# One decoder layer on eight cores: at most three weight loads in flight on SyncE's queue

### What does this kernel compute?

```python
def hybrid_layer(x, k_past, v_past, conv_state, ssm_state, p):
    h = rmsnorm(x, p['norm1_w'])
    q, k, v, z, xbc, dt, ga, gb = split(h @ p['w_in'])
    attn = stick_breaking_attention(rmsnorm(q), [k_past, rmsnorm(k)], [v_past, v], p['sb_bias'], past)
    xs, Bm, Cm = split(silu(causal_conv(xbc, conv_state)))
    y, ssm_new = ssd_chunked(xs, softplus(dt + p['dt_bias']), A, Bm, Cm, ssm_state)
    y = rmsnorm((y + p['d_skip'] * xs) * silu(z))
    merged = sigmoid(ga) * (attn @ p['w_pa']) + sigmoid(gb) * (y @ p['w_pb'])
    x = x + merged @ p['w_out']
    h2 = rmsnorm(x, p['norm2_w'])
    return x + (silu(h2 @ p['w_gate']) * (h2 @ p['w_up'])) @ p['w_down'], ...
```

### What does the change do?

SyncE now waits, ahead of the issue of piece p, until piece p - 3 has landed; so at most three of its loads are in flight. The wait for the home stays as it was. The first three pieces and the four loads of x ahead of them are issued as before, and no other engine's program changes.

```diff
 RAW = 12
 RING = 2
+AHEAD = 3
 LEAD = 3
@@
             for i in range(4):
                 sp.dma_start(x_in[:, 2 * i:2 * i + 2, :], x_t[:, 2 * i:2 * i + 2, :]).then_inc(sem(f"x_in{i}"), 16)
             for p in range(NP):
+                if p >= AHEAD:
+                    wait_piece(sp, p - AHEAD)
                 wait_home(sp, p)
                 sp.dma_start(weight(p), weights[p]).then_inc(sem(f"home_in{home_of[p][0]}"), 16)
             store_rows(sp, 0)
```

### What did one profiled run look like?

How to read it: one execution, slowest core, us unless ns; L and a number is a source line. 1 busy time by engine, 2 the same in 40 slices (tenths; PEclk the granted TensorE clock), 3 DMA queues, 4 the chain that set the end, 5 groups by cost and what they waited for, 6 DMA issues and landing times.

```text
span 486.7 us, 12561 instructions; the slowest of 8 cores (481.2 to 486.7 us)
## 1 busy us (share of the span) xinstructions
PE 457.8 (94%) x5463; PEld 347.0 (71%) x5463; DVE 206.2 (42%) x363; ACT 138.5 (28%) x287; POOL 80.2 (16%) x153
## 2 busy tenths in 40 slices
PE   3699989999999999999999989999998899998896
PEld 3478878898799766778778778555756566776453
DVE  0562157858785455644567473623301100102000
ACT  3643455545356356211242220300300300001000
POOL 2110010340302431100344030400600000000000
PEclk9999999999999998999998989899999999999899
DMA  8959972222431651037422634799999999999931
GB/s 210 250 186 333 313 244 88 88 88 88 156 112 45 208 182 43 29 134 222 160 61 96 193 108 161 224 323 300 266 301 342 331 311 318 331 329 310 328 121 26
DMA packets 27430, 96.83 MB, mean 199 GB/s; under 512 B 3664, under 2 KB 4240, under 8 KB 27120
## 3 DMA queue, kind: packets, MB, share of 16 engines
q1 hardware_dynamic: 24672, 89.32, 56.9%
q0 software_dynamic: 1888, 5.96, 4.7%
q10 hardware_dynamic: 816, 0.76, 0.6%
HBM read 93.41 MB, written 2.61 MB: 197 GB/s over the span
## 4 chain that ended last, share of the span: by engine, by line
PE 91%; DVE 4%; issue 2%; ACT 2%; DMA 1%; DVEq 0%; ACTq 0%
PE product_bank L905 40%; PE product_bank L847 10%; PE product_bank L848 9%; PE product_bank L850 9%; PE spare_bank L1163 3%; PE spare_bank L837 2%; PE spare_bank L1184 2%; PE spare_bank L1151 2%; PE spare_bank L1017 2%; PE spare_bank L1000 2%; PE spare_bank L1175 1%; DMA x_in<-x_t 1%; DVE x_in L1600 1%; DVE x_hl L1609 1%; PE spare_bank L1205 1%
## 5 line engine op out<-in xcount | busy, mean ns | idle before, releaser
L847 PE MATMUL product_bank<-x_hl,w_hi 128*128 128x260 f32 x384 | 106.3, 297 | 5.0 <-DVE x_hl L1609 4.8
L848 PE MATMUL product_bank<-x_hl,w_hi 128*128 128x260 f32 x384 | 102.3, 287 | 0.0
L847 PEld LDWEIGHTS product_bank<-x_hl,w_hi 128*128 128x128 f32 x384 | 74.6, 194 | 13.1 <-issue 10.2
L850 PE MATMUL product_bank<-x_hl,w_lo 128*128 128x260 f32 x384 | 78.8, 287 | 0.0
L848 PEld LDWEIGHTS product_bank<-x_hl,w_hi 128*128 128x128 f32 x384 | 74.3, 194 | 1.0 <-issue 1.0
L905 PE MATMUL product_bank<-w_raw,x_own_t 128*32 128x256 f32 (+1 forms) x1152 | 64.2, 376 | 0.0
L850 PEld LDWEIGHTS product_bank<-x_hl,w_lo 128*128 128x128 f32 x384 | 60.5, 193 | 0.0
L1587 DVE TENSOR_TENSOR w_lo<-w_raw,w_hi 128x1024 fp32r<-128x1024 f32 x24 | 29.9, 1245 | 63.0 <-ACT w_hi L1254 63.0
L905 PEld LDWEIGHTS product_bank<-w_raw,x_own_t 128*32 128x32 f32 x1152 | 35.4, 113 | 25.4 <-issue 7.8
L1748 DVE SCALAR_TENSOR_TENSOR conv_acc<-conv_src,par,conv_acc 128x523 f32<-128x523 f32 x60 | 48.7, 811 | 2.1
L1254 ACT ACTIVATE w_hi<-w_raw 128x1024 fp32r<-128x1024 f32 x24 | 25.4, 1060 | 29.4 <-PE product_bank L850 21.3
(11 more groups left out here) (276 smaller groups left out, 710.1 us busy)
## 6 DMA issues: line engine op xcount, KB each, us to landing
w_raw<-weights SPq DMA_DIRECT2D x108, 512.0 KB, 7.5
mixer_room<-weights SPq DMA_DIRECT2D x21, 512.0 KB, 19.5
w_after<-weights SPq DMA_DIRECT2D x16, 512.0 KB, 19.2
w_in_x<-weights SPq DMA_DIRECT2D x9, 512.0 KB, 20.2
x_in<-weights SPq DMA_DIRECT2D x6, 512.0 KB, 19.4
x_in<-x_t SPq DMA_DIRECT2D x4, 520.0 KB, 8.6
b_t<-weights SPq DMA_DIRECT2D x3, 512.0 KB, 18.8
conv_acc<-weights SPq DMA_DIRECT2D x3, 512.0 KB, 18.4
```

The costliest lines, as they stand in the source:

```text
L847: pe.matmul(out, w[0], x_hl[:, k, 0, cols], start=start, stop=False)
L848: pe.matmul(out, w[0], x_hl[:, k, 1, cols], start=False, stop=False)
L850: mm = pe.matmul(out, w[1], x_hl[:, k, 0, h * HALF:(h + 1) * HALF], start=False, stop=stop)
```

### How fast was the old version?

| | us |
|---|---|
| median of 3 runs | 488.32 (486.14 to 489.98) |
| the profiled execution | 488.44 |
| its span on the slowest core | 486.7 |
| spans of the 8 cores | 481.2 to 486.7 |
| mean granted TensorE clock of the cores | 0.975 to 0.986 |

### What was predicted before the run?

TensorE was taken to bound the kernel to about 310 us, then full DMA engines with TensorE nearly full to 465 us. Both stretches summed to 0 us, perhaps a microsecond either way: 489.0 us, range 483 to 501 us.

### Faster or slower?

New time over old: 1.0266, so slower.

| | before | with at most three loads in flight |
|---|---|---|
| median of 6 runs | 488.84 us | 502.22 us |
| ratio | | 1.0266 (95% interval 1.0222 to 1.0311) |
| span of the slowest core | 486.7 us (core 4) | 499.6 us (core 6) |
| GB/s over 350 to 450 us, mean of the 8 cores | 322 | 283 |

What follows compares the result with a forecast made beforehand.

Steps and rivals of the forecast that it cites:

- No loss before about 310 us: Up to about 310 us, TensorE-bound: fewer than three loads usually in flight, so the new wait costs 0 us.
- The late 19.6 us to landing are a queue of about 12 pieces: About 310 to 465 us: the 19.6 us from issue to landing are queueing behind about 12 pieces, not distance.
- The engines stay full with three in flight, with 1.4 us to spare: About 310 to 465 us: 3.2 us of transfer hides 1.8 us fixed, so pieces land when they did before.
- the fixed part: Late loads: of the 3.4 us a load takes with the queue almost to itself, about 1.8 us is fixed, 1.6 us transfer.
- A slack of 14 us pays for some of it: Stream's end near 467 us: last piece used about 14 us after landing, absorbing up to 9% rate loss over 155 us.
- The other side: Late stretch: engines drift over 1.4 us, early ones idle; 18% less rate, about 505 us; slower by over 1% given 32%.

### Why was the prediction wrong?

**The main cause.** With three loads in flight the 16 DMA engines of a core ran dry between pieces, and TensorE waited for weights. Over 350 to 450 us the busy share of the engines fell from 1.00 to between 0.85 and 0.92 on the eight cores and the rate from 322 to 283 GB/s, 12% less. The transfers themselves were hardly slower (205 against 201 ns for a packet of 4096 bytes): the loss of rate is nearly all idle time. A limit of four instead of three, with the same waits in SyncE's program, took 486.1 us; a limit of two took 544.9 us. The depth, not the wait, is what costs:

| loads in flight | GB/s, mean of 8 cores, 350 to 450 us | share, 8 cores | issue to landing, median us | time us |
|---|---|---|---|---|
| 2 | 223 | 0.72 to 0.75 | 4.7 | 544.9 |
| 3 | 283 | 0.85 to 0.92 | 5.5 | 502.2 |
| 4 | 313 | 0.98 to 1.00 | 6.5 | 486.1 |
| 6 | 328 | 1.00 | 9.4 | 486.5 and 487.2 |
| no limit (about 12) | 322 | 1.00 | 19.6 | 488.8 |

In each row the loads in flight times 0.524 MB over the time to landing give the rate (2: 223, 3: 286, 4: 323, 6: 335 GB/s; the landing is that of one core, in its profiled run). That is bookkeeping and explains nothing by itself; the cause is in the share, which is full from four on and not at three.

**No loss before about 310 us: right in the outcome, its reason only in part.** The prediction had it that fewer than three loads are usually in flight there. On the core shown before, three or more were in flight for 27% of the time over 60 to 90 us and for 3 to 13% of each stretch from there to 300 us. Over 30 to 60 us it had 6.3 loads in flight in the mean, and the limit brought the rate there down from 263 to 236 GB/s (mean of the eight cores); that no time was lost by it was not foreseen. With the limit put on only the pieces issued after about 295 us the kernel took 500.9 us, a ratio of 1.0225 (1.0157 to 1.0293) against 1.0266 (1.0222 to 1.0311) with the limit everywhere.

**The late 19.6 us to landing are a queue of about 12 pieces: right.** With six loads in flight the landing came 9.4 us after the issue and the rate was no lower, 328 GB/s.

**The engines stay full with three in flight, with 1.4 us to spare: the step that failed.** The prediction took 1.8 us of a load as fixed, from the quickest load of a quiet stretch, against 3.2 us of transfer of the two other loads. The mis-sized term is the fixed part. A piece in the busy stretch took 5.5 us with three in flight, so about 5.5 - 1.6 = 3.9 us stand outside its own share of the stream, more than the 3.2 us that the two others give. A piece has landed only when the last of the 16 engines has completed it. By the completion events in the trace of the changed kernel (cores 0 to 3, 193 pieces issued over 350 to 440 us) the first engine completed 3.8 us after the issue and the last 5.5 us after, in the mean, a spread of 1.7 us. For the loads issued over 90 to 300 us that landed within 3.8 us of their issue the two were 3.0 and 3.6 us, a spread of 0.6 us. So of the 1.9 us by which a busy load is slower than a quiet one, 0.8 us are there when its first engine completes and 1.1 us are spread between the engines. An engine that is early has at most the two other loads to work on, because SyncE waits for the latest. SyncE's own part is small: it issued 0.02 us after the landing. How much of the idle time comes from the spread and how much from the slower way of every piece under load is not shown. The run meant to tell, each piece in two halves refilled one by one, took 531.5 us, because transfers of 64 partitions ran slower by themselves (266 ns for a packet of 4096 bytes, 238 to 252 GB/s at a full share).

The Trainium skill ("DMA: Bandwidth & Descriptors", "Anatomy of one DMA") gives a fit of 2.0 us and bytes / 436e3 for one DMA issued from GpSimd, an estimate of 3.2 us for 0.524 MB. The loads here go out from SyncE, and the quiet ones took 3.4 to 3.7 us, close to it; the busy ones, three at a time, took 5.5 us. The same page ("Latency and other measured facts") has the latency of HBM grow with load; the growth of the time to landing at two, three and four in flight goes the same way, but no run here takes HBM's part out of it.

**A slack of 14 us pays for some of it: right in kind, too large in size.** In the mean of the eight cores the last weights landed at 486.5 us instead of 467.5 us, 19 us later, and the spans grew by 10 us (483.8 to 493.8 us). So 9 us were paid out of slack, and that was all there was: from the last landing to the end it was 16.2 us before and 7.3 us after, and those 7.3 us (the last step, the stores) cannot go. The prediction had read the end of the stream off the windows, near 467 us; on the core shown before, the last piece landed at 469.1 us, and TensorE's last step, which needs it, began 2.8 us before TensorE's end at 482.3 us; that is 10 us ahead and not 14. At 12% less rate over 155 us the stream is longer by 155 x (322 / 283 - 1) = 21 us, close to the 19 us measured; less a slack of 9 us that gives 12 us, between the 10 us of the mean span and the 13 us of the kernel's time.

**The other side, as the prediction had put it, is near what happened, and its number in part by luck.** Early engines that idle until the latest has landed the piece were forecast at 18% less rate and 505 us; it came at 12% less and 502 us. The spread was 1.7 us, above the 1.4 us that were to spare, but the later first completion under load is a part too. The two errors of its number, too much rate lost and too much slack, went against each other. It had too small a chance, and the range ended at 501 us: the margin of 1.4 us was the difference of a best case and a mean, and no row had shown what three loads at once take under load.

### What carries over to other kernels?

A limit on loads in flight is safe where the DMA engines stay full under it. The limit times the size of a load, divided by the time from issue to landing, is the rate that it allows, but only with the landing time **at that depth and under load**; the landing time of a lone load is no stand-in. In this kernel it went from 3.7 us in a quiet stretch to 4.7, 5.5 and 6.5 us with two, three and four in flight, and the knee lay between three and four loads of 512 KB. So the depth has to be tried, or taken with room to spare. Before counting a lower rate as time, subtract how far the last landing lies ahead of its use.

### What did the runs show that I had not expected?

Four loads in flight were faster than no limit: 486.1 against 489.6 us of before measured beside it, ratio 0.9921 (0.9887 to 0.9956), although the rate over 350 to 450 us was slightly lower, 313 against 322 GB/s. The waits of TensorE of 350 us and later that end at nothing the profile shows ("issue"), on core 4, first with no limit, then with four, then with six:

```profile
PE product_bank L905 <- issue: 4.5, 4, 2.0
```

```profile
PE product_bank L908 <- issue: 0.8, 2, 0.6
```

```profile
PE product_bank L908 <- issue: 2.0, 1, 2.0
```

Over the eight cores they are 2.6 to 4.5 us before, 0.2 to 1.7 us with four loads and 2.0 to 4.0 us with six, and the mean spans of the cores follow: 483.8, 481.2 and 483.7 us. In means that is 2.5 us of stalls and 2.6 us of span between no limit and four. The runs measured together say the same: the mean span of the cores is 483.4 us before (13 runs) and 480.4 us with four (9 runs). So the gain stands where these stalls went.

The traces also say what these stalls end with. With three loads in flight 34 of the 35 on the eight cores end less than 0.11 us after a piece has landed: those are waits for weights. Before, none of 22 does, with four loads one of 13, with six one of 18. But all 53 of these three kernels end 0.8 to 1.6 us after the end of a packet on the DMA queue that the profile names "instruction", which moves 16 KB at a time (packets, MB and share of the core shown before):

```profile
q8 instruction: 43, 0.70, 0.6%
```

Taken at random, a moment of that stretch lies so behind such a packet in about 12% of cases. That points to TensorE standing still until its next instructions have come in through the same DMA engines that the weights fill. That they come late because of the queue of weights, and why six loads stall it nearly as much as no limit, was not tested.

Loads of 64 partitions, two for each piece, filled the DMA engines' time (share 1.01 to 1.04) at 238 to 293 GB/s, where loads of 128 partitions reached 322 to 328 GB/s at a share of 1.00. A packet of 4096 bytes took 266 ns with three such pieces in flight and 231 to 274 ns on the eight cores with six, against 201 ns with whole pieces and no limit. The traces show that they are slower, not why.
